# A long fp32 layer stack on one core: query projection and attention order, one more expert position, and a reordered output norm

### What is the reference?

```python
h = h + short_conv_mixer(...); h = h + swiglu_ffn(...)                    # first block, layer 1
cq = rms_norm(h @ w_dq, q_norm_g)                                         # layer 2: latent attention ("mla")
q = (cq @ w_uq).reshape(b, s, N_HEADS, QK_NOPE_DIM + QK_ROPE_DIM)         # 8 heads of 128 plain + 64 rotary columns
q_nope = q[..., :QK_NOPE_DIM]
q_pe = apply_rope(q[..., QK_NOPE_DIM:], cos_h, sin_h)
attn = causal_block_attention(q_nope, q_pe, k_nope, k_pe, v)
h = h + attn.reshape(...) @ w_o; h = h + swiglu_ffn(...); x = rms_norm(h, final_norm_g)
# second block: w_in, then linear attention and grouped attention, w_out, then the experts
y = concat(gla_group(...), gqa_group(...)) @ w_out ; x = x + y
logits of 8 groups x 8 experts from rms_norm_2(x); each token takes 2 of the 64 experts
h = silu(xb @ w_gate[e]) * (xb @ w_up[e]); ys = h @ w_down[e]             # D 1024, expert width 512, fp32
out = rms_norm_2(x + sum of gated ys, final_gain)                         # 256 tokens x 1024
```

### What does the change do?

- Weights of the query projection are packed otherwise: a unit with the plain columns of four heads, one with the rotary columns of all eight heads, and two with the plain columns of two heads each. The rotary product is done once, 512 columns wide, instead of four times 128. One call of rotate turns all heads.
- Scores and maxima of head t+1 are issued ahead of the rest of head t. Four matmuls on zeros (keep_busy) stand before the second half of the keys.
- The operand of the output projection w_out (oT) lies in the work area, where it was in xT. So the expert place on xT (k = 3) can be loaded when the projections w_in have read xT, and the place on oT (k = 9) when w_out has.
- A twelfth place (APART) takes double 11 alone, in four pieces of 0.5 MB: two on the router's transposed input, one behind the constants and one on the buffer of the last norm's gain (frow). That gain is loaded later, among the doubles.
- The loop of experts begins at step 6 and not 10. The last copy of ScalarE in a round is issued after the round.
- The last norm works on halves of the columns: VectorE multiplies the second token tile by its gain while ScalarE squares the first, and ScalarE scales and stores a quarter of the output.

```diff
+    wr = sb("wr", [P, KD, NG + NE])
+    behind = -(-(nc.lookup_mloc(cst).addr + 4 * CONST["causal"][0]) // 32) * 32
+    assert nc.lookup_mloc(wr).addr + 4 * KD * (NG + NE) >= behind + 4 * D
+    late_consts = nc.alloc_sbuf_tensor_at("late_consts", [P, D], F32, offset=behind)
...
+    OUT_AT = WORK - 2 * KD * T
+    oT = [nc.alloc_sbuf_tensor_at(name, [P, KD, T], F32R, offset=nc.lookup_mloc(work).addr + 4 * (OUT_AT + KD * T * q))
+          for q, name in enumerate(("oT_hi", "oT_lo"))]
...
-    mla_units = [packed(name, q) for name, qs in (("dq_units", range(2)), ("dkv_units", range(2)), ("uq_units", range(2)), ("ukv_units", [0]),
-                                                  ("uq_units", range(2, 4)), ("ukv_units", [1]), ("wo_units", range(4))) for q in qs]
+    mla_units = [packed(name, q) for name, qs in (("dq_units", range(2)), ("dkv_units", range(2)), ("uq_first_units", [0]), ("uq_rope_units", [0]),
+                                                  ("ukv_units", [0]), ("uq_last_units", range(2)), ("ukv_units", [1]), ("wo_units", range(4))) for q in qs]
...
-        def plain_queries(unit, b):
+        def plain_queries(unit, b, heads):
 
             unit_ready(pe, unit)
-            hi, lo = weights(unit, 3, 384)
-            for hh in range(2):
+            hi, lo = weights(unit, 3, NOPE * heads)
+            for hh in range(heads):
                 for k in range(3):
...
+        def rotary_queries(unit, b):
+
+            unit_ready(pe, unit)
+            hi, lo = weights(unit, 3, ROPE * HEADS)
...
                     ts = slice(tt * P, tt * P + P)
-                    m = [w[:, k, :].rearrange("p (h c) -> p h c", c=192)[:, :, NOPE:192] for w in (hi, lo)]
-                    last = passes(pe, bank(rot_bank, P, T * tt + P * (q % 2)).rearrange("p (h c) -> p h c", c=ROPE), xS_hi[:, k, ts], xS_lo[:, k, ts],
-                                  m[0], m[1], k == 0, k == 2)
+                    last = passes(pe, bank(b + tt), xS_hi[:, k, ts], xS_lo[:, k, ts], hi[:, k, :], lo[:, k, :], k == 0, k == 2)
             last.then_inc(s("used"), 1)
...
+        def rotated(half):
+
+            pe.wait_ge(s("qpe"), 1)
...
-                    last = pe.transpose(bank(b, P, c * T + tt * P), wk(QPE + 512 * tt + 256 * half + c * P, P), ident)
+                    last = pe.transpose(bank(half, P, c * T + tt * P), wk(QPE + 512 * tt + 256 * half + c * P, P), ident)
             last.then_inc(s("qpe_T"), 1)
...
+        def scores(t):
+
+            r = slice(64 * (t % 2), 64 * (t % 2) + 64)
+            if t >= 2:
+                pe.wait_ge(s("sc_read"), t - 1)
...
+            last.then_inc(s("scores"), 1)
...
         def head(t):
-            if t < HEADS:
...
+            if t + 1 < HEADS:
+                scores(t + 1)
...
         pe.wait_ge(*mark("cq_lo", 2))
-        queries(u + 4, 0, 0, 4)
-        queries(u + 5, 1, 1, 4)
+        plain_queries(u + 4, 0, 4).then_inc(s("used"), 1)
+        rotary_queries(u + 5, 4)
...
-        plain_queries(u + 7, 5)
+        plain_queries(u + 7, 6, 2).then_inc(s("plain"), 1)
         pe.wait_ge(*mark("cl_lo", 1))
         pe.wait_ge(s("kpt"), 1)
         keys(u + 6, 2)
-        values(u + 6)
         pe.wait_ge(s("qn_read"), 2)
-        rotated(0, 0)
-        pe.wait_ge(s("v_read"), 1)
-        rotary_queries(u + 7, 2, 6)
+        values(u + 6, 2)
+        for half in range(2):
+            rotated(half)
         pe.wait_ge(s("kn_read"), 1)
         pe.wait_ge(s("qpt"), 1)
-        head(0)
-        plain_queries(u + 8, 4)
+        scores(0)
+        pe.wait_ge(s("qpt"), 2)
+        scores(1)
+        plain_queries(u + 8, 4, 2).then_inc(s("used"), 1)
         head(1)
-        rotary_queries(u + 8, 3, 6)
+        pe.wait_ge(s("qn_read"), 3)
+        keep_busy(pe, 4, 5)
+        keys(u + 9, 4)
         head(2)
-        pe.wait_ge(s("qn_read"), 4)
-        keys(u + 9, 4)
+        pe.wait_ge(s("v_read"), 1)
+        values(u + 9, 1)
+        pe.wait_ge(s("kn_read"), 2)
         head(3)
-        pe.wait_ge(s("kn_read"), 2)
-        rotated(1, 4)
-        values(u + 9)
-        pe.wait_ge(s("qpt"), 2)
...
-        def rotate(half, b):
+        def rotate(b):
             for tt in range(TT):
-                x = bank(b, T, T * tt).rearrange("p (g c) -> p g c", c=64)
-                halves_rope(dve, x, wk(QPE + 512 * tt + 256 * half, 256).rearrange("p (g c) -> p g c", c=64), tt, HEADS // 2)
+                x = bank(b + tt).rearrange("p (g c) -> p g c", c=64)
+                halves_rope(dve, x, wk(QPE + 512 * tt, 512).rearrange("p (g c) -> p g c", c=64), tt, HEADS)
             dve.sem_inc(s("qpe"), 1)
...
+        def maxima(t):
+            m = 32 + 8 * (t % 2)
+            sm = wk(SM + 384 * (t % 2), 384)
+            dve.wait_ge(s("scores"), t + 1)
...
         def head(t):
+            if t + 1 < HEADS:
+                maxima(t + 1)
             if t < HEADS:
...
-        rotate(0, 4)
+        rotate(4)
         ahead_lo(dve, u + 5)
-        values_read(u + 6, 0)
+        values_read(u + 7, 0)
+        maxima(0)
+        head(0)
         ahead_lo(dve, u + 6)
-        head(0)
+        head(1)
         ahead_lo(dve, u + 7)
-        head(1)
-        dve.wait_ge(s("used"), u + 9)
-        rotate(1, 6)
         head(2)
+        values_read(u + 9, 1)
+        head(3)
         ahead_lo(dve, u + 8)
-        head(3)
-        values_read(u + 9, 1)
         head(4)
...
+            by_token(pe, U_WOUT + q, ACC, oT, [2 * q, 2 * q + 1], 2, D, 512, q == 0, q == 3,
                      between=first_rows(pe, "mix", "n2") if q == 3 else None).then_inc(s("used"), 1)
 
...
     def place(d):
 
+        if d == APART:
+            return APART
         if d >= RING_FROM:
             d = RING_FROM + (d - RING_FROM) % IN_RING
-        return d % SLOTS
+        return (d - (d > APART)) % SLOTS
...
-        if k in (2, 3):
-            return wk((0, 10240)[k - 2], 2 * UNIT).rearrange("p (u n) -> p u n", u=2)
-        if k in (4, 9):
+        if k in (2, 9):
+            return wk(0 if k == 2 else OUT_AT, 2 * UNIT).rearrange("p (u n) -> p u n", u=2)
+        if k in (3, 4):
             return x_slots[:, 2:4, :] if k == 4 else x_slots[:, 0:2, :]
         at = RAW + 2 * ((U_WOUT + 1 + k - 6) % SPLIT)
         return ring[:, at:at + 2, :]
...
+    APART_LOADS = 3
+
+    def apart_chunk(k):
+
+        at = (wk(XT2, D), wk(XT2 + D, D), frow[:, :], late_consts[:, :])[k]
+        return at.rearrange("p (s c) -> p s c", s=2)
...
-            elif k in (2, 3):
+            elif k == 2:
                 sp.wait_ge(*mark("osum", 1))
+            elif k == 3:
+                sp.wait_ge(s("used"), U_WOUT)
             elif k == 4:
...
+        def apart(r):
+
+            def chunk(dst, k, n):
+                sp.dma_start(dst, a["moe_units"][APART, :, D * k:D * (k + n)]).then_inc(landed(APART), 16)
+
+            if isinstance(r, int):
+                sp.wait_ge(s("rlogits"), 1)
+            chunk(wk(XT2, 2 * D), 0, 2)
+            chunk(late_consts[:, :], 3, 1)
+            if isinstance(r, int):
+                sp.wait_ge(s("choices"), 1)
+            else:
+                sp.wait_ge(s("rows_loaded"), r * 16)
+            chunk(frow[:, :], 2, 1)
...
                     whole(d, d)
+                apart(r)
             else:
                 whole(KEPT, KEPT)
-                for k in range(SLOTS - 1):
+                for k in (0, 3, 1, 2, 4, 5, 6, 7, 8, 9):
                     first_free(k)
                     d = k + (k >= KEPT)
                     whole(d, d)
-            for d in range(SLOTS, RING_FROM + IN_RING):
+                apart(r)
+            for d in range(APART + 1, RING_FROM + IN_RING):
                 refill(r, d)
+            sp.wait_ge(s("moe_read"), r * DOUBLES + (APART + 1))
+            sp.dma_start(frow[:, :], a["final_gain_2"][None, :].broadcast_to([P, D])).then_inc(s("rows_loaded"), 16)
...
-            w = double(at, d).rearrange("p u (k s c) -> p (u k) s c", k=2, s=2)
+            if d == APART:
+                pe.wait_ge(landed(d), at[0] * (16 * APART_LOADS) + 16 * APART_LOADS)
+                w = [apart_chunk(k) for k in range(4)]
+            else:
+                w = double(at, d).rearrange("p u (k s c) -> p (u k) s c", k=2, s=2)
+                w = [w[:, k] for k in range(4)]
...
+            act.wait_ge(s("moe_read"), done * DOUBLES)
+            act.activation(wk(YS + BLK, BLK), bank(0, BLK), ACT.Copy).then_inc(s("y_out"), 1)
+
...
     def end_act(act, n):
+
         act.wait_ge(s("combined"), n + 1)
         for tt in range(TT):
-            act.activation(by_part(wk(SQ[0], D)), sums(tt), ACT.Square, scale=1.0 / 32, accum_out=small[:, tt:tt + 1]).then_inc(s("all_ssq"), 1)
-            act.wait_ge(*mark("end_ssq", tt + 1))
-            act.activation(small[:, 2 + tt:3 + tt], small[:, tt:tt + 1], ACT.Copy, bias=EPS).then_inc(s("all_mean"), 1)
+            for part in range(2):
+                if (tt, part) != (0, 0):
```

(175 more changed lines are left out.)

25 lines of the change are left out of this document (6 added, 19 removed).

### What does the profiler show before the change?

One profiled execution on the slowest core, in us unless ns is written; L12 is line 12 of the kernel. 1 busy time (PEld: TensorE's weight loads), 2 busy tenths in 40 slices (PEclk: granted clock), 3 DMA queues, 4 the chain that ended last, 5 costly groups with the idle time before them and its releaser, 6 DMA issues.

```text
span 1631.9 us, 30013 instructions
## 1 busy us (share of the span) xinstructions
PE 1318.6 (81%) x12937; PEld 999.5 (61%) x12937; DVE 538.3 (33%) x908; ACT 441.7 (27%) x752; POOL 63.1 (4%) x83
## 2 busy tenths in 40 slices
PE   8999999999999999999666666667667666667665
PEld 7989999877999989776333343333344333334332
DVE  6666555766655568641000000000000000000001
ACT  5344343644434456521110110111011011011011
POOL 3000000001000007000000000000000000000000
PEclk9999999999999999999998898898889899888898
DMA  9555554433555544399999999999999999999997
GB/s 356 189 179 180 180 186 145 158 130 124 188 191 180 189 162 181 156 360 428 426 428 427 429 429 428 429 428 429 429 429 429 429 429 429 428 429 429 427 429 306
DMA packets 45790, 519.53 MB, mean 318 GB/s; under 512 B 5536, under 2 KB 5797, under 8 KB 8229
## 3 DMA queue, kind: packets, MB, share of 16 engines
q1 hardware_dynamic: 44496, 517.12, 78.0%
q0 software_dynamic: 1040, 1.52, 0.3%
q10 hardware_dynamic: 196, 0.08, 0.0%
HBM read 517.65 MB, written 1.05 MB: 318 GB/s over the span
## 4 chain that ended last, share of the span: by engine, by line
DMA 47%; PE 45%; DVE 4%; ACT 2%; issue 1%; another core or an unknown queue 0%; SPq 0%; POOL 0%; DVEq 0%; ACTq 0%
DMA ring<-in_moe_units 43%; PE ps L265 11%; PE ps L267 11%; PE ps L266 11%; PE ps L2069 6%; DMA kept_slot<-in_moe_units 3%; DVE w_split L230 1%; PE ps L2078 1%; ACT w_split L226 1%; DVE xT_lo L512 1%; PE ps L2092 0%; PE ps L2112 0%; PE ps L432 0%; DMA work<-in_conv_w 0%
## 5 line engine op out<-in xcount | busy, mean ns | idle before, releaser
L2069 PE MATMUL ps<-ring,work 128*32 128x256 f32 x2944 | 203.4, 423 | 101.7 <-DMA ring<-in_moe_units 101.7
L265 PE MATMUL ps<-xT_hi,w_split 128*128 128x256 f32 x960 | 269.3, 281 | 1.9 <-DVE xT_lo L512 1.9
L267 PE MATMUL ps<-xT_hi,w_split 128*128 128x256 f32 x960 | 268.2, 279 | 0.0
L266 PE MATMUL ps<-xT_lo,w_split 128*128 128x256 f32 x960 | 268.0, 279 | 0.0
L230 DVE TENSOR_TENSOR w_split<-ring,w_split 128x2048 fp32r<-128x2048 f32 (+2 forms) x105 | 235.2, 2243 | 98.7 <-ACT w_split L226 97.5
L2270 DVE TENSOR_TENSOR work<-ps,work 128x128 f32<-128x128 f32 x64 | 18.7, 291 | 747.8 <-ACT work L2194 747.8
L226 ACT ACTIVATE w_split<-ring 128x2048 fp32r<-128x2048 f32 (+2 forms) x109 | 203.7, 1871 | 153.1 <-PE ps L267 153.1
L2078 PE MATMUL ps<-ring,work 128*32 128x256 f32 x1888 | 137.9, 440 | 108.8 <-DMA ring<-in_moe_units 108.8
L2069 PEld LDWEIGHTS ps<-ring,work 128*32 128x32 f32 x2944 | 98.2, 119 | 196.4 <-issue 78.9
L265 PEld LDWEIGHTS ps<-xT_hi,w_split 128*128 128x128 f32 x960 | 180.0, 188 | 4.1 <-issue 3.1
L266 PEld LDWEIGHTS ps<-xT_lo,w_split 128*128 128x128 f32 x960 | 180.1, 188 | 0.9
(11 more groups left out here) (343 smaller groups left out, 1528.1 us busy)
## 6 DMA issues: line engine op xcount, KB each, us to landing
ring<-in_moe_units SPq DMA_DIRECT2D x150, 2048.0 KB, 27.1
ring<-in_ffn_units SPq DMA_DIRECT2D x66, 1024.0 KB, 4.9
x_slots<-in_moe_units SPq DMA_DIRECT2D x32, 2048.0 KB, 26.2
ring<-in_conv_units SPq DMA_DIRECT2D x15, 1024.0 KB, 11.7
work<-in_moe_units SPq DMA_DIRECT2D x6, 2048.0 KB, 16.4
ring<-in_win_units SPq DMA_DIRECT2D x9, 1024.0 KB, 4.8
kept_slot<-in_moe_units SPq DMA_DIRECT2D x3, 2048.0 KB, 21.2
ring<-in_wo_units SPq DMA_DIRECT2D x4, 1024.0 KB, 5.7
```

The costliest lines, as they stand in the source:

```text
L265: pe.matmul(out_ap, stat_hi, mov_hi, start=first, stop=False, skip_group_check=True)
L266: pe.matmul(out_ap, stat_hi, mov_lo, start=False, stop=False, skip_group_check=True)
L267: return pe.matmul(out_ap, stat_lo, mov_hi, start=False, stop=last, skip_group_check=True)
L2069: last = pe.matmul(ps[CAP * j:CAP * j + CAP, b, 0:BLK], xstat[:, 4 * half + k, CAP * lane:CAP * lane + CAP], w[:, k, j // 2, BLK * (j % 2) ...
```

### How long did it take before?

| | before |
|---|---|
| median of 3 runs | 1634.04 us (1632.05 to 1634.54) |
| profiled execution, its own time | 1633.71 us |
| its span | 1631.9 us |
| mean granted TensorE clock | 0.939 |
| PE, VectorE, ScalarE busy | 81%, 33%, 27% of the span |
| HBM read, mean over the span | 517.65 MB, 318 GB/s |
| DMA from about 735 us to the end | 427 to 429 GB/s in nearly every fortieth of the span |
| chain of waits, share of the span | DMA 47%, PE 45%, VectorE 4%, ScalarE 2% |

### What did the forecast say?

TensorE's order of work bounds the kernel up to the experts, DMA at 427 to 429 GB/s from about 735 us; 4.5 + 3.7 + 1.2 = 9.4 us takes 1634.0 to 1624.6 us, forecast 1624.5 us, range 1619 to 1630 us.

### Did it help?

The edit saved 0.74% of the run time.

| | before | changed |
|---|---|---|
| median | 1633.62 us (1632.05 to 1634.54, 4 runs) | 1622.62 us (1621.45 to 1624.33, 4 runs) |
| profiled execution, its own time | 1633.71 us | 1621.45 us |
| its span | 1631.9 us | 1619.7 us |

The ratio is 0.9926, 95% interval 0.9899 to 0.9953. The medians differ by 11.0 us, the two profiled spans by 12.2 us.

The account below looks back on a forecast made before the run.

Parts of the forecast that it names:

- Attention: Latent attention stage: wider rotary product and scores issued ahead, less the matmuls on zeros, save 4.5 us, all on the path.
- one wide rotary product in place of four narrow ones: Latent attention: 18 matmuls of 512 columns take about 4.2 us instead of 7.8 us for four units, saving 3.6 us.
- TensorE's wait of 1.45 us on ScalarE: Latent attention: issuing scores ahead should remove this wait and some smaller ones.
- Four matmuls on zeros: Latent attention: they take about 1 us of the saving back.
- What the attention saves reaches the end: Attention to experts: all 4.5 us lie on the path, since the experts' first loads and choices move with it.
- Experts: Expert loads: a twelfth double in DMA's second idle gap saves 4.9 us, minus 1.2 us for the gain: 3.7 us.
- The early load of the expert place on xT: Before the first refill: it mostly lengthens DMA's first gap, because the next places wait for events of their own.
- Last norm and stores: Tail after the experts: halves, overlap and a smaller last store should give 1.2 us.
- The strongest way to the other side: TensorE waits on VectorE in attention, and the piece awaiting router's choices delays first refills: 1636 us; no separate chance given.

### Why was the prediction mostly right, and which steps missed?

The kernel became 11.0 us faster (1633.62 to 1622.62 us), where 9.4 us were summed and 1624.5 us forecast. The main cause is the changed latent attention, and in it the new packing of the query weights. The attention moved the first load of the experts from 627.8 to 620.9 us; with the attention alone put back the kernel took 1630.41 us, 7.8 us more than the changed one, and with the new packing kept and only the order of the heads put back it took 1623.1 us, 0.5 us more. The second cause is the twelfth expert place: without it the kernel took 1625.67 us, 3.0 us more. The sum came close partly by errors that cancel: in the traces the attention gave 2.4 us more than counted, a stretch of lower clock that only the trace of before has gave 1.45 us that nobody counted, and the last norm gave 1.0 us less.

- **Attention: 4.5 us predicted, 6.9 us in the traces. Mis-sized, and one part put down to the order of the heads, where the packing alone removes it.** The term for one wide rotary product in place of four narrow ones held. The rotary columns took 1.95 + 1.96 + 2.06 + 2.04 = 8.0 us in four products and take 4.2 us in one (318.68 to 322.87 us), which is 3.8 us less where 3.6 us were counted. The step that failed gave TensorE's wait of 1.45 us on ScalarE to the order of the heads (scores and maxima of the next head issued ahead). It was a wait for the copy of the second half of the rotated queries, which stood behind head 3 on ScalarE. With all rotary columns produced and turned at once there is no second half that comes late, and the wait is gone even with the heads in their own turn (0.3 us for the copy of the first half is left). Whether the order ahead alone would have removed it too is not shown: head 3 on ScalarE had waited 3.11 us for its maximum. The wait of 0.9 us before the third rotary product went with that product, too, and was not priced by itself. With scores and maxima put back into their own turn and the packing kept, the first expert load came only 0.7 us later. So the order ahead is worth 0.7 us and the packing, with the cost of the zeros in it, 6.2 us: 3.8 us of matmuls and 2.6 us of waits (3.24 us before, 0.62 us then), less 1.0 us for the matmuls on zeros; where the other 0.8 us come from stays open.
- **Four matmuls on zeros: 1 us predicted, 0.96 us in the traces.** Without them the kernel took 1620.71 us, 1.9 us less in the medians, and the granted clock in the attention stayed at 1.00. In these runs the change is better without them.
- **What the attention saves reaches the end: held.** The experts' first loads wait for events of TensorE's earlier stages. With the attention put back, the stretch from the first refill (the first load into an expert place that TensorE has read) to the last matmul stayed at 890.6 us, against 890.9 us.
- **Experts: 3.7 us predicted, 3.6 us in the traces.** In nearly every fortieth of the span after the first refill DMA runs at 427 to 429 GB/s before and at 426 to 430 GB/s in the changed kernel, so the length of the stream of experts is its bytes. Before, it took 894.5 us, with the twelfth place 890.9 us, and with the twelfth place taken away from the changed kernel 894.2 us (1625.67 us in all). The double of 2.1 MB is worth 4.9 us at that rate, and the gain's 0.5 MB, which used to go in the gap, takes 1.2 us back. The Trainium skill, page "DMA: Bandwidth & Descriptors", section Bandwidth, has 425 GB/s for 16 MB loaded with one core running and puts the ceiling near 435 GB/s. The rates of these traces, 426 to 430 GB/s, agree.
- **The early load of the expert place on xT adds nothing by itself: held.** With that place loaded late, as before, the kernel took 1623.33 us, and from the first refill to the last matmul it was 890.8 us. The early load, for which w_out's operand was moved into the work area, thus only lengthens the first idle gap of DMA, because the places after it wait for events of their own.
- **Last norm and stores: 1.2 us predicted for halves, overlap and a smaller last store; 0.2 us in the traces. Mis-sized.** From the last matmuls' end to the first store's issue it is 3.8 us in both forms. The halves on VectorE take 0.75 us each where one scaling of a whole tile took 1.24 us (2.47 for two), so splitting adds 0.26 us a tile, and the first result still waits for the same chain of square sum, mean and power. The last store is issued about 0.4 us earlier, at 4.6 instead of 5.0 us after the last matmuls, but the end comes 3.8 us after it instead of 3.5 us. With the old last norm in the changed kernel it was 8.2 us from the last matmuls to the end, against 8.35 us with the new one, and the new one varies from 8.3 to 8.6 us between traces, so the 0.2 us are no gain either.
- **The strongest way to the other side did not come.** It was that TensorE would wait on VectorE, busy over 7 of 10 us in the attention, and that the piece of the twelfth double that needs the router's choices would delay the first refills. TensorE does not wait on VectorE there: one wait of 0.3 us, on ScalarE, is left between the rotary product and the output projection. The piece that waits for the router's choices was issued 8.3 us ahead of the first refill.
- **Not foreseen: 1.45 us between the first expert load and the first refill.** In the trace of before TensorE's granted clock read 0.60 and 0.83 in two windows of 3 us from 655 to 661 us; in the trace of the changed kernel it read 1.00 there. This is no effect of the change that can be counted on. In all eight traces this stretch follows the clock and not the edit: it took 99.4 to 99.6 us in the three without a fall (changed, without the twelfth place, without the zeros), 100.6 to 101.1 us in the four with a fall of 3 to 4 us (before, attention put back, heads in their own turn, place on xT loaded late), and 112.1 us in the one with 27 us of it (old last norm). The changed kernel's profiled execution is its fastest, which is why the traces differ by 12.2 us and the medians by 11.0 us.

### What carries over to other kernels?

Before a wait is given to the order of work, look up what the releasing instruction writes and what that instruction itself stood behind. Here a copy for the second half of a split product ended the longest wait, and producing the whole at once removed it, with the small matmuls. Where DMA is at its rate until the end, one more buffer is worth the bytes that it lets into an idle gap, less whatever used that gap; an earlier load into a gap that another event ends is worth nothing. Splitting a short last stage for overlap pays only if the first result comes earlier, so write out that chain step by step first.

### What did the runs show of the hardware?

- The granted clock of TensorE fell to 0.50, which is 1.2 of 2.4 GHz, for 3 to 24 us in the stretch of the linear attention (between 648 and 675 us) in five of the eight traces, and for some 7 us near 338 us with the attention put back, at places that differ between kernels with the same work there. The kernel with the old last norm has the same instructions as the changed one up to the last norm; its trace shows the fall of 24 us and the changed kernel's none. Eight transposes took 1.91 us in before at the low level and 1.04 us in the changed kernel at the high one.

```profile
656.10 1.91 PE L1323 MATMUL ps<-cst,work 128*128 128x128 f32 x8
```
```profile
649.15 1.04 PE L1333 MATMUL ps<-cst,work 128*128 128x128 f32 x8
```

- In before, TensorE had been busy 0.84 of 2 us (653 to 655 us) ahead of the fall. In the changed kernel it was busy 0.64 of the corresponding 2 us and the clock stayed up, so the idle time just ahead does not decide it alone. The Trainium skill, page "TensorE: Matmul & The Clock Gate", Part 1, says that the clock of a core running alone has only these two levels, set by how busy the array has lately been, and that the moment of the change varies from run to run. The traces show only the two levels (0.50 and 1.00, with values between them only where a window holds both), and falls at moments that differ from trace to trace. What brings the low level on here stays open.
- The fall of 24 us, with the 3 us that followed it, cost 12.5 us (112.1 against 99.6 us between the same marks), that of before 1.4 us. The first is as large as the whole gain of the change.
